# Attention in a two-layer decoder trunk: the product of transposed probabilities with V written as two matmuls of 64 stationary columns

## The chip, the cores and the metric

The kernel runs on one core of a Trainium2 chip. The metric is the device time of one execution in microseconds (us); the figure for the kernel before is the median of three executions.

## The reference

A trunk of two layers over 512 tokens of width 1024. Layer 0 mixes tokens with gated DeltaNet and RWKV-7 heads, layer 1 with native sparse attention of 16 query heads in 2 key/value groups, head size 64. Each mixer is followed by a squared-ReLU MLP with 4096 hidden units. The part that the change touches is the attention of layer 1; cut to that:

```python
sc = einsum('bghqd,bgnd->bghqn', qb, kc)                  # compressed branch
o_c = einsum('bghqn,bgnd->bghqd', masked_softmax(sc, ...), vc)
...
ss = einsum('bghqd,bgqkd->bghqk', qb, ksel)               # selected blocks
p_s = masked_softmax(ss, (kpos <= t[:, None])[:, :, None])
o_s = einsum('bghqk,bgqkd->bghqd', p_s, vsel)
...
sw = einsum('bghqd,bgkd->bghqk', qb, kwb)                 # sliding window
p_w = masked_softmax(sw, wmask)
o_w = einsum('bghqk,bgkd->bghqd', p_w, vwb)
o = gb[..., 0:1] * o_c + gb[..., 1:2] * o_s + gb[..., 2:3] * o_w
```

With 512 tokens, 16 selected blocks of 64 tokens and a window of 512, the selected and the window branch are both plain causal attention over all 512 tokens, each with its own keys and values.

## The kernel before

All weights stream from HBM through a ring of four slots (`ring`). The program is a chain of stages on four engines, which meet between stages: input projection, chunked recurrence of layer 0 (`chunk_pe`), output projection, MLP, projection of layer 1, its preparation (`prep_pe`), compressed attention (`cmp_pe`), causal attention (`att_pe` and its partners), output projection, MLP. Most of TensorE's time goes to the projections and MLPs, written as three matmuls by `mm3` (L301 to L303).

The causal attention is cut into **units**. `UNITS` lists 16 of them for each pair of heads: head `hb` (2) x branch `b` (2: selected, window) x tile `i` of 128 queries (4). Eight pairs of heads make 128 units; `over_blocks` runs the first pair, then a loop over six, then the last. A unit of tile i reaches over k = i + 1 tiles of 128 keys, so k is 1, 2, 3, 4, 1, 2, ... in turn. A unit takes these steps:

- TensorE, `scores`: q times the high and the low part of K (L1835, L1836) and a matmul that adds the causal mask (L1837), into `bank[u % 4]`.
- VectorE: the negated row maximum, `nmax` (L1932).
- ScalarE: exp with that bias and the row sum, into `pb` (L1902).
- TensorE, `turn`: k transposes of 128x128 (L1848), into `bank[4 + u % 2]`.
- VectorE or ScalarE, `turned_out`: a copy to `pT` (L1886).
- TensorE, `values`: k matmuls with 128 columns of `pT` as the stationary and 64 columns of V (`f1`) as the moving operand, accumulated over the key tiles (L1859), into 64 columns of `bank[6 + hb]`.
- VectorE, `combine` (once in eight units): division by the sums, gates, addition into `yat`.

TensorE's order is written by hand in `block`: for each u the scores of unit u + 3 (`LEAD`), the transposes of unit u, the values of unit u - 2. After every eighth scores it waits for its own last matmul (L1841) to let GpSimd replace the queries in `qb`. In the last pair of heads the values of the last three units stand one behind the other.

```python
for k in range(i + 1):
    ins = pe.matmul(bank[6 + hb][:, c:c + HD], pT[:, u % 4, k * P:(k + 1) * P], f1[:, k, v0:v0 + HD],
                    start=(k == 0), stop=(k == i))
```

Operands there are 32-bit floats: the program has each such matmul once, and the trace has two records of it, each with a weight load of its own (320 matmuls at L1859, 640 records). The matmuls of L1835 to L1837 and the transposes have one record each.

One other place has matmuls of 64 stationary columns on alternating halves, in the recurrence of layer 0. There head h writes partitions 0 to 63 or 64 to 127 of `bank[6]`, by turns, with two matmuls for each head:

```python
for h in range(RH):
    p, r = h // 2, slice(64 * (h % 2), 64 * (h % 2) + 64)
    dst = bank[6][r, 64 * p:64 * p + 64]
    pe.matmul(dst, aT[:, p, m * P + r.start:m * P + r.stop], Ub[:, 64 * h:64 * h + 64], start=True, stop=False)
    ins = pe.matmul(dst, fT[:, KRB + p, PAD + m * P + r.start:PAD + m * P + r.stop], hv(fT, p, h), start=False, stop=True)
```

These are L895 and L896. The matmuls just ahead of them (L888, L889) and just behind (L813) have 128 stationary columns. A third kind, L1683 in `prep_pe`, has 64 stationary columns on the first half alone, and stands behind transposes of 128 columns (L1661).

Of the kernel before, what the change touches and what calls it, by code (L numbers as in the profile page):

```python
# [29 lines left out]
P = 128  # L30
# [12 lines left out]
QH, KG, HD = 16, 2, 64  # L43
# [102 lines left out]
def program(nc, wstream, x, pos, params, consts, rows, out):  # L146
    with ExitStack() as ctx:
        sems = {}

        def sem(name):  # L150
            if name not in sems:
                sems[name] = ctx.enter_context(nc.semaphore(name))
            return sems[name]

        def sb(name, shape, dt=F32, c=ctx):
            return c.enter_context(nc.sbuf_tensor(name, shape, dt))

        bank = [ctx.enter_context(nc.psum_tensor(f"bank{i}", [P, 512], F32)) for i in range(8)]
# [1277 lines left out]
        f1 = sb("f1", [P, NT, QW + 6 * KVW + 3 * QH], c=l1)  # L1436
# [41 lines left out]
        pT = sb("pT", [P, 4, T], c=l1c)  # L1478
# [323 lines left out]
        def over_blocks(eng, block, chain=None, links=0):  # L1802

            block(0, 0, True, False)
            with eng.Fori(0, NBLK - 2) as it:
                if chain:
                    chain.enter(it, links)
                block(it, 1, False, False)
                if chain:
                    chain.leave(NBLK - 2)  # L1810
            block(0, NBLK - 1, False, True)
# [11 lines left out]
        def att_pe(pe):  # L1823
            pe.sem_inc(sem("p_turned"), PB_FREE)
            pe.sem_inc(sem("pv_done"), PT_FREE)

            def scores(it, n0, u):
                hb, b, i = UNITS[u % NU]
                w = (i + 1) * P
                g, s = hb % KG, bank[u % 4]  # L1830
                if u % 8 == 0:
                    pe.wait_ge(sem("qb_in"), it * 2 + ((n0 + u) // 8 + 1))
                pe.wait_ge(sem("p_sb"), it * NU + (n0 + u + 1))
                q = qb[:, hb, i * P:(i + 1) * P]
                pe.matmul(s[:, 0:w], q, kH[:, b, g, 0:w], start=True, stop=False)  # L1835
                pe.matmul(s[:, 0:w], q, kL[:, b, g, 0:w], start=False, stop=False)  # L1836
                pe.matmul(s[:, i * P:w], msk[:, 0, :], msk[:, 1, :], start=False, stop=True).then_inc(sem("s_psum"), 1)  # L1837
                if u % 8 == 7:

                    pe.wait_ge(sem("s_psum"), it * NU + (n0 + u + 1))  # L1840
                    pe.sem_inc(sem("q_free"), 1)  # L1841

            def turn(it, n0, u):
                hb, b, i = UNITS[u]
                pe.wait_ge(sem("p_sb"), it * NU + (n0 + u + 1 + SC_FREE))
                pe.wait_ge(sem("pT_even" if u % 2 == 0 else "pT_odd"), it * (NU // 2) + ((n0 + u) // 2 + 1))
                for k in range(i + 1):
                    ins = pe.transpose(bank[4 + u % 2][:, k * P:(k + 1) * P], pb[:, u % 4, k * P:(k + 1) * P], ident)  # L1848
                ins.then_inc(sem("p_turned"), 1)

            def values(it, n0, u):
                hb, b, i = UNITS[u % NU]
                pe.wait_ge(sem("pT_even" if u % 2 == 0 else "pT_odd"), it * (NU // 2) + ((n0 + u) // 2 + 2))
                if u % 8 == 0:
                    pe.wait_ge(sem("combined"), it * 2 + ((n0 + u) // 8 + 1))
                v0 = (VS if b == 0 else VW) + (hb % KG) * HD
                c = (b * NT + i) * HD
                for k in range(i + 1):
                    ins = pe.matmul(bank[6 + hb][:, c:c + HD], pT[:, u % 4, k * P:(k + 1) * P], f1[:, k, v0:v0 + HD],  # L1859
                                    start=(k == 0), stop=(k == i))  # L1860
                ins.then_inc(sem("pv_done"), 1)

            def block(it, blk, first, last):
                n0 = blk * NU
                for u in range(NU):
                    if not last or u + LEAD < NU:
                        scores(it, n0, u + LEAD)
                    turn(it, n0, u)
                    if not first or u >= 2:
                        values(it, n0, u - 2)  # L1870
                if last:
                    values(it, n0, NU - 2)
                    values(it, n0, NU - 1)

            for u in range(LEAD):
                scores(0, 0, u)
            over_blocks(pe, block)
# [329 lines left out]
```

## Time and profile before

| what | value |
|---|---|
| median of three runs | 1819.51 us (1815.55 to 1821.46) |
| the profiled execution's own time | 1820.02 us |
| its span in the trace | 1818.2 us |
| TensorE matmuls (PE) busy | 1583.9 us, 87% |
| weight loads (PEld) busy | 1314.3 us, 72% |
| VectorE (DVE) busy | 881.8 us, 48% |
| ScalarE (ACT) busy | 660.5 us, 36% |
| GpSimd (POOL) busy | 118.6 us, 7% |
| L1859, the product with V | 640 records, 85.4 us |
| mean granted TensorE clock | 0.921 of full speed |

The span runs from the first to the last instruction. Records of matmuls overlap, because a matmul enters the array before the one ahead has left it: the distance between two starts tells what a matmul costs in a stream, and the recorded duration is longer. In a form such as `128*64 128x256` the first pair is the stationary operand (rows * columns), the second the moving one.

### The profile page before, as it was taken

The numbers are of one execution on the slowest core, as the hardware profiler recorded it, in microseconds if no ns is written. First come the engines' busy times: TensorE is split into PE (matmuls) and PEld (weight loads), VectorE is DVE, ScalarE is ACT, GpSimd is POOL, SyncE is SP. The second block draws the span as 40 slices with busy tenths as digits, with TensorE's granted clock in tenths as the row PEclk, the third lists the DMA queues.
The fourth block names the chain that finished last, engine by engine and source line by source line (L and its number), as shares of the span: only waits on it lengthen the run. The fifth ranks groups of instructions, "written<-read, shape, count | busy, mean of one in ns | idle before, by whom it ended". The sixth has DMA issues, their size and how long they took to land. (4 is left out here: it accounts for less than half of the span.)

```text
span 1818.2 us, 22725 instructions
## 1 busy us (share of the span) xinstructions
PE 1583.9 (87%) x8185; PEld 1314.3 (72%) x8185; DVE 881.8 (48%) x1347; ACT 660.5 (36%) x1215; POOL 118.6 (7%) x172
## 2 busy tenths in 40 slices
PE   3999987888948599999997896599998499999996
PEld 3888535777946488888885684489986388888885
DVE  3665334676573645324424425656663644324423
ACT  4333232444432434114412324346652534114421
POOL 0111002222140000000000000000100000000000
PEclk9999866999978699999998897699999699999999
DMA  5333000000014133323330231000003033333331
GB/s 185 93 103 94 0 1 1 1 1 1 1 58 162 35 104 104 102 84 99 111 95 32 93 93 60 34 1 0 0 1 116 18 111 93 94 103 93 107 91 47
DMA packets 32244, 119.16 MB, mean 66 GB/s; under 512 B 3616, under 2 KB 3616, under 8 KB 32032
## 3 DMA queue, kind: packets, MB, share of 16 engines
q1 hardware_dynamic: 29616, 109.10, 19.6%
q10 hardware_dynamic: 2544, 8.92, 1.3%
q8 instruction: 56, 0.92, 0.2%
q14 instruction: 28, 0.23, 0.0%
HBM read 115.91 MB, written 2.10 MB: 65 GB/s over the span
## 5 line engine op out<-in xcount | busy, mean ns | idle before, releaser
L294 DVE TENSOR_TENSOR wl_m<-ring,wh_m 128x1024 fp32r<-128x1024 f32 x144 | 176.5, 1226 | 224.8 <-ACT wh_m L286 223.4
L286 ACT ACTIVATE wh_m<-ring 128x1024 fp32r<-128x1024 f32 x144 | 152.8, 1061 | 276.4 <-PE bank L303 255.9
L301 PE MATMUL bank<-uh_m,wh_m 128*128 128x512 f32 x512 | 201.6, 394 | 12.5 <-DVEq L1401 10.6
L302 PE MATMUL bank<-ul_m,wh_m 128*128 128x512 f32 x512 | 201.0, 393 | 0.0
L303 PE MATMUL bank<-uh_m,wl_m 128*128 128x512 f32 x512 | 200.7, 392 | 0.0
L301 PE MATMUL bank<-wh_m,hh 128*128 128x512 f32 x512 | 199.2, 389 | 0.0
L302 PE MATMUL bank<-wl_m,hh 128*128 128x512 f32 x512 | 199.2, 389 | 0.0
L303 PE MATMUL bank<-wh_m,hl 128*128 128x512 f32 x512 | 199.2, 389 | 0.0
L1410 DVE TENSOR_TENSOR hraw<-hraw 128x512 f32<-128x512 f32 x64 | 44.3, 693 | 171.6 <-ACT hraw L1388 171.6
L301 PEld LDWEIGHTS bank<-uh_m,wh_m 128*128 128x128 f32 x512 | 97.2, 190 | 34.2 <-POOLq L258 5.7
L1388 ACT ACTIVATE hraw<-bank 128x512 f32<-128x512 f32 x64 | 38.2, 597 | 222.5 <-PE bank L303 222.5
L303 PEld LDWEIGHTS bank<-uh_m,wl_m 128*128 128x128 f32 x512 | 97.2, 190 | 20.5
L302 PEld LDWEIGHTS bank<-ul_m,wh_m 128*128 128x128 f32 x512 | 97.3, 190 | 20.2
L301 PEld LDWEIGHTS bank<-wh_m,hh 128*128 128x128 f32 x512 | 96.1, 188 | 20.0
L303 PEld LDWEIGHTS bank<-wh_m,hl 128*128 128x128 f32 x512 | 96.1, 188 | 20.0
L302 PEld LDWEIGHTS bank<-wl_m,hh 128*128 128x128 f32 x512 | 96.1, 188 | 19.9
L320 PE MATMUL bank<-con,utok 128*128 128x128 f32 x128 | 30.1, 423 | 74.8 <-DVE utok L357 74.8
L301 PE MATMUL bank<-uh,wh 128*128 128x512 f32 x216 | 85.2, 394 | 5.4 <-DVEq L446 5.4
L1902 ACT ACTIVATE pb<-bank,nmax 128x128 f32<-128x128 f32 (+3 forms) x128 | 67.4, 526 | 60.8 <-DVE nmax L1932 60.7
L1932 DVE TENSOR_REDUCE nmax<-bank 128x1 f32<-128x128 f32 (+3 forms) x128 | 61.2, 488 | 50.8 <-PE bank L1837 49.4
L1859 PE MATMUL bank<-f,pT 128*128 128x64 f32 x640 | 85.4, 265 | 0.0
L302 PE MATMUL bank<-ul,wh 128*128 128x512 f32 x216 | 85.0, 394 | 0.0
(381 smaller groups left out, 2956.7 us busy)
## 6 DMA issues: line engine op xcount, KB each, us to landing
ring<-in_wstream_dram SPq DMA_DIRECT2D x200, 512.0 KB, 3.6
rowbuf<-in_rows_dram ACTq DMA_DIRECT2D x6, 512.0 KB, 7.4
xres<-in_x_dram SPq DMA_DIRECT2D x1, 2048.0 KB, 12.1
xres<-in_x_dram ACTq DMA_DIRECT2D x1, 2048.0 KB, 7.7
out_dram<-xres ACTq DMA_DIRECT2D x4, 512.0 KB, 3.2
prerow<-in_rows_dram ACTq DMA_DIRECT2D x3, 512.0 KB, 8.5
con<-in_consts_dram SPq DMA_DIRECT2D x1, 1127.5 KB, 7.4
par<-in_params_dram SPq DMA_DIRECT2D x1, 955.5 KB, 13.9
```

The source lines that it names most:

```text
L286: a.sig(a.e.activation(dn[2][:, c % RING, :], slot(c), ACT.Copy), sem("w_hi"), it * per + c + 1)
L294: v.sig(v.e.tensor_tensor(dn[3][:, c % RING, :], slot(c), dn[2][:, c % RING, :].bitcast(F32), ALU.subtract), sem("w_lo"), it * per + c + 1)
L301: pe.matmul(out, lh, rh, start=start, stop=False)
L302: pe.matmul(out, lh, rl, start=False, stop=False)
L303: return pe.matmul(out, ll, rh, start=False, stop=stop)
L320: ins = pe.transpose(bank[2 * i + k // 4][:, (k % 4) * P:(k % 4 + 1) * P], ut[:, i % 2, k * P:(k + 1) * P], ident)
L1388: a.sig(e.activation(hraw[:, s % 2, :], bank[s % 4][:, :], ACT.Relu), sem("relu_done"), it * HF + (hb + s + 1))
L1410: v.sig(e.tensor_tensor(h, h, h, ALU.mult), sem("h_sq"), it * HF + (hb + s + 1))
L1859: ins = pe.matmul(bank[6 + hb][:, c:c + HD], pT[:, u % 4, k * P:(k + 1) * P], f1[:, k, v0:v0 + HD], start=(k == 0), stop=(k == i))
L1902: e.activation(pb[:, u % 4, 0:w], bank[u % 4][:, 0:w], ACT.Exp, bias=nmax[:, u:u + 1], accum_out=rsum[:, u:u + 1]).then_inc(sem("p_sb"), 1)
L1932: e.tensor_reduce(nmax[:, u:u + 1], bank[u % 4][:, 0:w], AX.X, ALU.max, negate=True).then_inc(sem("s_max"), 1)
```

## The change

```diff
@@ -1856,8 +1856,9 @@
                 v0 = (VS if b == 0 else VW) + (hb % KG) * HD
                 c = (b * NT + i) * HD
                 for k in range(i + 1):
-                    ins = pe.matmul(bank[6 + hb][:, c:c + HD], pT[:, u % 4, k * P:(k + 1) * P], f1[:, k, v0:v0 + HD],
-                                    start=(k == 0), stop=(k == i))
+                    for r in (0, 64):
+                        ins = pe.matmul(bank[6 + hb][r:r + 64, c:c + HD], pT[:, u % 4, k * P + r:k * P + r + 64], f1[:, k, v0:v0 + HD],
+                                        start=(k == 0), stop=(k == i))
                 ins.then_inc(sem("pv_done"), 1)
```

Each matmul at L1859 becomes two, at L1860 of the new file: the first takes the first 64 queries of the tile as its stationary columns and writes partitions 0 to 63, the second the other 64 and writes partitions 64 to 127. Both move the same 64 columns of V. For k key tiles the two halves alternate k times. The semaphore is still raised once per unit, by the last matmul.

On TensorE, in the loop over pairs of heads, two successive units with k = 4 and k = 1 in `values` (a pair such as 128x64 is output partitions x columns; `f` is V):

```order
 L1848 MATMUL bank<-con,pb 128x128 x2
-L1859 MATMUL bank<-f,pT 128x64 x4
+L1860 MATMUL bank<-f,pT 64x64 x8
 L1835 MATMUL bank<-kH,qb 128x256
 L1836 MATMUL bank<-kL,qb 128x256
 L1837 MATMUL bank<-msk 128x128
 L1848 MATMUL bank<-con,pb 128x128 x3
-L1859 MATMUL bank<-f,pT 128x64
+L1860 MATMUL bank<-f,pT 64x64 x2
 L1835 MATMUL bank<-kH,qb 128x384
 L1836 MATMUL bank<-kL,qb 128x384
```

Nothing moves against anything else: at each unit the matmuls of half width stand where those of full width stood, between the transposes of one unit and the scores of another.

## Rows read from the trace of the kernel before

**Rows 1.** The page: share of the span by engine.
```profile
PE 1583.9 (87%) x8185; PEld 1314.3 (72%) x8185; DVE 881.8 (48%) x1347; ACT 660.5 (36%) x1215; POOL 118.6 (7%) x172
```

**Rows 2.** Busy time, granted clock, DMA by stretch: layer 0's recurrence, the attention.
```profile
core 0: us, PE busy (x) PEld busy (x) DVE busy (x) ACT busy (x) POOL busy (x), PEclk, DMA share, GB/s
310.00:515.00 205.00, 185.87 (x1567) 169.15 (x1568) 127.77 (x276) 89.13 (x244) 40.48 (x74) 1.00 0.01 2
1215.00:1355.00 140.00, 135.08 (x1140) 130.09 (x1138) 92.97 (x230) 84.91 (x271) 11.64 (x24) 1.00 0.00 0
```

**Rows 3.** Waits of TensorE's matmuls, 1215 to 1355 us: in total, times, longest.
```profile
PE bank L1848 <- PE bank L1837: 4.9, 13, 0.4
```

**Rows 4.** Groups of L1859 and L1848: durations ns min/median/max, first and last start us.
```profile
L1859 PE MATMUL bank<-f,pT x640: 222/275/276, 1198.2 to 1361.0; 128*128 128x64 f32 x160
L1848 PE MATMUL bank<-con,pb x320: 270/273/435, 1195.8 to 1359.1; 128*128 128x128 f32 x160
```

**Rows 5.** Timeline of weight loads (start us, us, operation), attention, four units' values.
```profile
1269.02 0.97 PEld L1859 LDWEIGHTS bank<-f,pT 128*128 128x128 f32 x8
1269.91 0.19 PEld L1835 LDWEIGHTS bank<-kH,qb 128*128 128x128 f32 x1
...
1270.56 0.30 PEld L1859 LDWEIGHTS bank<-f,pT 128*128 128x128 f32 x2
1270.78 0.19 PEld L1835 LDWEIGHTS bank<-kH,qb 128*128 128x128 f32 x1
...
1271.63 0.53 PEld L1859 LDWEIGHTS bank<-f,pT 128*128 128x128 f32 x4
1272.08 0.19 PEld L1835 LDWEIGHTS bank<-kH,qb 128*128 128x128 f32 x1
```

**Rows 6.** Timeline of matmuls over the same stretch: transposes, values, scores.
```profile
1271.30 0.60 PE L1848 MATMUL bank<-con,pb 128*128 128x128 f32 x4
1271.74 0.56 PE L1859 MATMUL bank<-f,pT 128*128 128x64 f32 x4
1272.10 0.48 PE L1835 MATMUL bank<-kH,qb 128*128 128x512 f32 x1
```

**Rows 7.** Timeline of matmuls, recurrence: from full width to halves (L895, L896), back.
```profile
361.87 0.39 PE L889 MATMUL bank<-fT,xres 128*128 128x64 f32 x2
362.19 0.34 PE L895 MATMUL bank<-Ub,aT 128*64 128x64 f32 x4
362.35 0.29 PE L896 MATMUL bank<-fT 128*64 128x64 f32 x4
362.47 0.33 PE L895 MATMUL bank<-Ub,aT 128*64 128x64 f32 x4
...
363.05 0.33 PE L896 MATMUL bank<-fT 128*64 128x64 f32 x4
363.32 0.84 PE L813 MATMUL bank<-Ti,Ac 128*128 128x128 f32 x5
```

**Rows 8.** Group of L896, 360 to 366 us: durations min/median/max.
```profile
L896 PE MATMUL bank<-fT x16: 222/222/223, 362.4 to 363.2; 128*64 128x64 f32 x16
```

**Rows 9.** Timelines at the transposes L1661 ahead of L1683: matmuls, then weight loads.
```profile
1129.07 1.04 PE L1661 MATMUL bank<-con,dupq 128*128 128x128 f32 x8
1130.03 1.08 PE L1683 MATMUL bank<-ring,XP 128*64 128x256 f32 x4
1130.03 0.84 PEld L1683 LDWEIGHTS bank<-ring,XP 128*64 128x64 f32 x5 [0.17 <-issue]
```

## The prediction

> **What bounds the kernel now.** I read the page first: matmuls fill 87% of the span, and no other engine comes near [rows 1]. Then the stretches. In the attention, matmuls are busy 135.08 of 140 us, VectorE 93, ScalarE 85, DMA nothing, and TensorE's clock is granted in full [rows 2]. Then the waits: in those 140 us TensorE stands still 4.9 us in all, always for its own mask matmul, at the hand-over of the queries that comes once in eight units [rows 3]. So the attention stage lasts as long as TensorE's own stream of instructions, and a microsecond that the change takes out of that stream or puts into it is a microsecond of the kernel. The product with V is the largest group of it, 640 records [rows 4].
>
> The recorded durations don't tell what this group costs, since records overlap. The starts do. From the first weight load of a unit's values to the weight load of the next scores it is 0.22 us for one key tile, 0.45 for two, 0.89 for four [rows 5]. That is 0.223 us for a matmul of the program, at every k. It also says that the seams cost nothing today: the load for the values begins while the last transpose is still being streamed. The four transposes' group ends at 1271.90, the last of them lasted 0.273 [rows 4, 6], so it began at 1271.63, and at 1271.63 the values' load begins too [rows 5].
>
> **Removed.** 320 matmuls of the program at 0.223 us: 71.4 us.
>
> **Added: the halves in a stream.** The trace has this very form elsewhere. L895 and L896 have 64 stationary columns, 64 moving ones, 128 rows and the two output halves by turns. After the first group their rows of four records begin 0.12 us apart: from 362.35 to 363.05 there are six steps, 0.70 us, so 0.117 us for four records [rows 7]. Four records is what one old matmul becomes (two halves, two records each). A single record alone is recorded as 0.222 us long [rows 8]; one record every 0.029 us can only be had because the two halves work side by side. So the new stream costs 320 x 0.117 = 37.4 us, and the split by itself gains **34.0 us** (0.106 for each of 320).
>
> **Added: the seams.** What speaks against the change is in the same rows. Where the width changes from 128 to 64 columns, nothing overlaps. L889's last record ends at 361.87 + 0.39 = 362.26 and L895 begins at 362.19, 0.07 before that end [rows 7]. Behind transposes, as in the attention, it is the same: L1661 ends at 1130.11, and L1683's weight load and matmul begin at 1130.03, 0.08 before that end, with 0.17 us in which the loads stood still [rows 9]. A transpose is recorded as 0.273 us long [rows 4], so the values' first load will begin 0.20 us after the start of the last transpose, where it now begins with it. **Entry: 0.20 us.** On the way back, the whole piece from L895's start to L813's, 362.19 to 363.32, is 1.13 us for 32 records, and eight times 0.117 is 0.94 of that [rows 7]; the remaining **0.19 us** is the ramp at the start and the drain at the end. The lower bound on it is the drain alone: the last record of L896 ends at 363.38, was 0.222 long [rows 8] and so began at 363.16, 0.16 before L813. I take 0.17, between 0.16 and 0.19 and nearer the bound, since units here have one to four key tiles and the piece of 32 records has more places to lose time in. Entry and exit together 0.37 us, bounds 0.36 and 0.39.
>
> The Trainium skill has this as a rule: in "TensorEngine Tiling (Array Packing)", section "Tiling Modes", changing the tiling mode (not merely the tile) drains TensorE. By that rule alone, without a price, both seams are exposed; the trace agrees with it at every change of width (0.07 to 0.08 us before the recorded end of the matmul ahead).
>
> How often: `values` is called 128 times, and but for the last three calls each stands between transposes and scores, which have 128 columns. That makes 126 pairs of seams, 126 x 0.37 = **46.6 us** (45.4 to 49.1).
>
> **Nothing else.** Per unit the sum is 0.37 - 0.106 k: +0.26, +0.16, +0.05 and -0.05 us for k = 1, 2, 3, 4. No unit gets longer by more than 0.26 us, in a stage where the other engines idle a third of the time and wait for TensorE. They stay hidden. The written-out code grows by 120 matmuls (40 in each of the three blocks); no wait for code stands among TensorE's waits [rows 3], and I cost it at nothing. The semaphore is raised as often as before.
>
> **The sum.** -34.0 + 46.6 = **+12.6 us** (bounds +11.4 and +15.1). Against the profiled execution's 1820.0 us that is 1832.6; the median of the runs shown is 0.5 lower, so I say **1832 us** for the median. 0.3%, or 5.5 us, is about what a measurement of this kernel can tell from no change.
>
> **Rivals.**
> *A. The seams are hidden (faster).* The place is the load of the first half behind the last transpose, and the load of the scores behind the last half. If these overlap as all loads of the attention do now [rows 5, 6], only the gain is left: 1820 - 34 = 1786 us. It decides at a price of 34.0 / 126 = 0.27 us for a pair of seams; below that the kernel gets faster. With only the entry exposed it would be -34 + 25 = -9, 1811 us. For it: a wait for transposed probabilities might cover a seam. Against: TensorE hardly waits there [rows 3], and both kinds of seam are seen at 0.07 to 0.08 us before a recorded end [rows 7, 9].
> *B. The halves don't run side by side (much slower).* In rows 7 each half gets four records in turn, here two; if a half had to wait for the other, a record would cost twice 0.029, four of them 0.234 us, about the old 0.223. Then the gain becomes a loss of 3.5 us and the seams stand whole: 1820 + 3.5 + 46.6 = 1870 us. If only a switch of key tile lost something, say the 0.04 us by which the first step of rows 7 (0.16) exceeds the later ones, there are 192 of those: 8 us more, 1840. For it: the order is finer. Against: in rows 7 the sides change 7 times without a visible step.
> The Trainium skill speaks for B too: "TensorE: Matmul & The Clock Gate", section on row and column tiling, says that weight loads overlap matmuls in flight only where the row groups differ, and both halves here use all rows; the trace disagrees, with its 0.117 us for four such records, and I follow the trace.
> *C. The clock.* With TensorE draining twice a unit the grant could fall from 2.4 GHz to 1.2. Ten microseconds at half speed would add about 5. Against: the recurrence kept the full grant over 205 us with matmuls busy 186 [rows 2], with drains like these in it. A small chance, at the top of the range.
> *D. The change does nothing to the time.* That needs gain and seams to cancel, a price near 0.27, which no row shows.
>
> **How the numbers follow.** Forecast (seams at 0.36 to 0.39, side by side): 0.72. B with a partial loss, 1838 to 1848: 0.09; B whole: 0.03; C: 0.03. A, one or both seams hidden: 0.08. D: 0.05. Slower by over 0.3%: 0.87; within 0.3%: 0.06; faster: 0.07. The range reaches from 1824, where a pair of seams costs 0.30, to 1843, which takes in the key-tile loss and most of B's partial cases.
>
> **What would show it.** Right: the records of the product double to 1280; from a unit's first load of values to the next scores' load about 0.29 us at k = 1 and 0.64 at k = 4 (now 0.22 and 0.89); that first load 0.20 us after the start of the last transpose; four records every 0.12 us inside; the attention stage 12 to 13 us longer, clock still 1.00, every other stage the same. Wrong: a stage that gets shorter (A), four records in over 0.2 us (B), a clock under 1.00 in the attention (C), or new waits of TensorE for VectorE or ScalarE.

## The result and the profile after

The changed kernel takes **1828.02 us** (median of 6 runs, 1825.89 to 1830.28) where the kernel before takes 1818.62 (6 runs, 1815.42 to 1821.46): ratio 1.0052, 95% interval 1.0039 to 1.0065. It is 9.4 us slower; 12.6 were forecast.

The page of the changed kernel, to be held against [rows 1]: TensorE has 640 records more, and yet its weight loads are busy for less time.

```profile
PE 1589.6 (87%) x8825; PEld 1294.8 (71%) x8825; DVE 883.1 (48%) x1347; ACT 660.5 (36%) x1215; POOL 115.6 (6%) x172
```

The group of the product, now L1860 (durations ns min/median/max, first and last start us), against [rows 4]:

```profile
L1860 PE MATMUL bank<-f,pT x1280: 222/222/271, 1194.1 to 1365.7; 128*64 128x64 f32 x183
```

The stretch 1215 to 1355 us, against [rows 2], and TensorE's waits in it, against [rows 3]:

```profile
1215.00:1355.00 140.00, 135.14 (x1581) 107.43 (x1577) 89.67 (x218) 79.61 (x256) 8.88 (x24) 1.00 0.00 1
```
```profile
PE bank L1848 <- PE bank L1837: 4.9, 13, 0.4
```

The clock is still granted in full, and the one wait is the old one, to the tenth. The other engines have less to do in the same 140 us: the stage as a whole has become longer.

The timeline of the weight loads, against [rows 5] (start us, us, operation, in brackets the idle time before it), for k = 4, 1 and 2:

```profile
1269.39 0.55 PEld L1860 LDWEIGHTS bank<-f,pT 128*64 128x64 f32 x16 [0.17 <-issue]
1270.01 0.19 PEld L1835 LDWEIGHTS bank<-kH,qb 128*128 128x128 f32 x1
...
1270.85 0.20 PEld L1860 LDWEIGHTS bank<-f,pT 128*64 128x64 f32 x4 [0.17 <-issue]
1271.11 0.19 PEld L1835 LDWEIGHTS bank<-kH,qb 128*128 128x128 f32 x1
...
1272.16 0.31 PEld L1860 LDWEIGHTS bank<-f,pT 128*64 128x64 f32 x8 [0.17 <-issue]
1272.54 0.19 PEld L1835 LDWEIGHTS bank<-kH,qb 128*128 128x128 f32 x1
```

And of the matmuls, against [rows 6]:

```profile
1271.63 0.60 PE L1848 MATMUL bank<-con,pb 128*128 128x128 f32 x4
1272.16 0.45 PE L1860 MATMUL bank<-f,pT 128*64 128x64 f32 x8
```

From the first load of the values to the next scores' load it is now 0.26, 0.38 and 0.62 us for k = 1, 2 and 4 (before 0.22, 0.45, 0.89). Each key tile adds 0.12 in place of 0.22. But the loads stand still for 0.17 us ahead of 95 of the 128 products (for 0.12 at 1273.84, where a single transpose stands ahead). The four transposes end at 1271.63 + 0.60 = 1272.23, the last began 0.27 earlier, at 1271.96, and the product's load comes at 1272.16, 0.20 later; before, it came at the same moment.

Most of the difference lies in one stage. I take it from the first scores to the first transpose behind the stage, both from the first start in these groups (before, before, after, after):

```profile
L1835 PE MATMUL bank<-kH,qb x128: 305/420/667, 1193.6 to 1355.0; 128*128 128x128 f32 x32, 128*128 128x256 f32 x32, 128*128 128x384 f32 x32, 128*128 128x512 f32 x32
L1948 PE MATMUL bank<-con,yat x32: 272/272/328, 1363.5 to 1366.9; 128*128 128x128 f32 x32
```
```profile
L1835 PE MATMUL bank<-kH,qb x128: 326/441/659, 1189.4 to 1360.3; 128*128 128x128 f32 x32, 128*128 128x256 f32 x32, 128*128 128x384 f32 x32, 128*128 128x512 f32 x32
L1949 PE MATMUL bank<-con,yat x32: 272/349/449, 1368.1 to 1373.2; 128*128 128x128 f32 x32
```

The stage lasted 169.9 us before and lasts 178.7 now: **+8.8 us**, beside the 9.4 between the medians. The rest of the span was 1648.3 and 1645.5 us in these two traces, so the two spans themselves differ by 6.0; over all fourteen traces of this study the rest lies between 1643 and 1649, with no link to the edit. That is as wide as most effects below, so I read the stage first and the whole time second. Each stage is that of one trace. The clock does not disturb the comparison: over the stage the mean grant is 0.99 in every trace but g4's, where it is 0.93.

### The profile page after: what moved, and what is told of

Its sections match the earlier page's. It is cut to its first block and busy times, and to the rows that moved or that the text cites. A ratio compares the mean times of both kernels' runs of the same rounds, so it can differ in the third digit from the quotient of the medians.

```text
span 1824.2 us, 24005 instructions
## 1 busy us (share of the span) xinstructions
PE 1589.6 (87%) x8825; PEld 1294.8 (71%) x8825; DVE 883.1 (48%) x1347; ACT 660.5 (36%) x1215; POOL 115.6 (6%) x172
## 5 line engine op out<-in xcount | busy, mean ns | idle before, releaser
L303 PE MATMUL bank<-uh,wl 128*128 128x512 f32 x216 | 84.7, 392 | 0.0
```

What stands on the lines that cost most here:

```text
L303: return pe.matmul(out, ll, rh, start=False, stop=stop)
```

## Experiments

The stage by the same two groups, for every run. Each ratio is against the runs of the kernel before that were taken beside it; it can differ from the quotient of the medians by up to 0.0011.

| run | edit, against the changed kernel unless said | median us | ratio to before (95%) | stage us |
|---|---|---|---|---|
| before | | 1817 to 1819 | 1 | 169.9 |
| changed | | 1828.02 | 1.0052 (1.0039 to 1.0065) | 178.7 |
| e1 | halves in the outer loop | 1841.21 | 1.0126 (1.0108 to 1.0143) | 193.0 |
| e2 | both halves on the same partitions | 1861.59 | 1.0240 (1.0223 to 1.0257) | 215.7 |
| e3 | one half only | 1825.45 | 1.0038 (1.0023 to 1.0054) | 178.4 |
| e4 | quarters | 1822.21 | 1.0031 (1.0018 to 1.0044) | 176.7 |
| e5 | before, halves at k = 4 only | 1812.98 | 0.9975 (0.9965 to 0.9986) | 167.6 |
| g1 | before, products of 4 units gathered | 1820.67 | 1.0020 (1.0009 to 1.0031) | 173.0 |
| g2 | products of 2 units gathered | 1809.76 | 0.9952 (0.9935 to 0.9969) | 160.0 |
| g3 | products of 4 units gathered | 1806.74 | 0.9931 (0.9909 to 0.9953) | 157.2 |
| g4 | products of 8 units gathered, 8 pT | 1830.34 | 1.0065 (1.0045 to 1.0085) | 182.7 |
| h1 | before, without TensorE's own wait | 1813.30 | 0.9978 (0.9966 to 0.9991) | 165.4 |
| h2 | quarters, gathered by 2, no own wait | 1806.47 | 0.9939 (0.9917 to 0.9960) | 160.3 |
| h3 | halves, gathered by 4, no own wait | 1801.72 | 0.9911 (0.9893 to 0.9930) | 156.4 |

### Do the halves work side by side? e2 and e3

```diff
-    ins = pe.matmul(bank[6 + hb][r:r + 64, c:c + HD], pT[...], f1[...],
-                    start=(k == 0), stop=(k == i))
+    ins = pe.matmul(bank[6 + hb][0:64, c:c + HD], pT[...], f1[...],
+                    start=(k == 0 and r == 0), stop=(k == i and r == 64))
```

> The changed kernel with both matmuls of a pair writing partitions 0 to 63 of the bank (the output is then the sum of both halves' products there; the other 64 queries of a tile get nothing). As many records of the same form, but one half of the array does them all. Theory 1 (the gain comes from two halves working side by side, each at one record in 0.058 us): four records take 0.234 us in place of 0.117, so the piece is 0.35 + 0.234 k us, 320 times 0.117 more than the changed kernel: +37 us, 1865 us. Rival (records of 64 stationary columns are simply cheap, 0.029 us each, wherever they write): as the changed kernel, 1828 us.

```diff
-    for r in (0, 64):
+    for r in (0,):
```

> The changed kernel with the product for the first 64 queries of each tile alone (the other 64 are left out). Half the records, all on one half of the array, same number of seams. Theory 1 (side by side, each half limited by its own stream): the left-out half was free, the time is that of the changed kernel within 1 to 2 us, 1827 us; the piece is 0.34 + 0.117 k us. Rival (the records go through one after the other at 0.029 us): half of 37 us is saved, 1809 us.

Weight loads of e2 at k = 1 and 4, then of e3 at k = 1 and 4:

```profile
1272.03 0.31 PEld L1860 LDWEIGHTS bank<-f,pT 128*64 128x64 f32 x4 [0.17 <-issue]
1272.41 0.19 PEld L1835 LDWEIGHTS bank<-kH,qb 128*128 128x128 f32 x1
...
1276.47 1.01 PEld L1860 LDWEIGHTS bank<-f,pT 128*64 128x64 f32 x16 [0.17 <-issue]
1277.54 0.19 PEld L1835 LDWEIGHTS bank<-kH,qb 128*128 128x128 f32 x1
```
```profile
1276.30 0.54 PEld L1860 LDWEIGHTS bank<-f,pT 128*64 128x64 f32 x8 [0.17 <-issue]
1276.90 0.19 PEld L1835 LDWEIGHTS bank<-kH,qb 128*128 128x128 f32 x1
...
1277.74 0.19 PEld L1860 LDWEIGHTS bank<-f,pT 128*64 128x64 f32 x2 [0.17 <-issue]
1278.00 0.19 PEld L1835 LDWEIGHTS bank<-kH,qb 128*128 128x128 f32 x1
```

On one half, sixteen records need 1.07 us; on two halves they needed 0.62. From k = 1 (0.38) to k = 4 (1.07) each key tile adds 0.23 us, twice the 0.12 of the changed kernel, and the stage is 37.0 us longer than the changed kernel's, as expected (1861.59 us in all, where 1865 was expected). e3 has eight records where the changed kernel has sixteen (the other 64 queries of each tile get no product), and takes 0.60 for 0.62 us: the second half's work was free. Its stage is 178.4 us. So a record costs 0.058 us on its own half, and two halves share no part of that. Both rivals fall. With the second half left out, the kernel is still slower than before, although its stream is shorter: that points at the seams, which g2 and g3 below test.

### How near must they stand? e1

```diff
-    for k in range(i + 1):
-        for r in (0, 64):
+    for r in (0, 64):
+        for k in range(i + 1):
```

> The changed kernel with the two loops of the product exchanged: all key tiles of the first half of the queries, then all of the second half. Same matmuls, same seams, only the distance in the program between the two halves grows (from 2 records to 2k). Theory 1 (the halves run side by side because the second half's records start although earlier records of the first half still wait for their turn): as the changed kernel, the piece from the last transpose's start to the next scores' load 0.47, 0.58, 0.70, 0.82 us for k = 1 to 4, 1828 us. Rival (side by side only for records that stand next to each other): at k = 4 the halves run mostly one after the other, up to 0.06 us for each of up to 16 records, 0.35 us more at k = 4, 0.2 at k = 3, 0.1 at k = 2, none at k = 1: up to 0.65 us in four units, 32 times, 21 us, up to 1849 us.

Weight loads of e1 at k = 3, 4, 1 and 2:

```profile
1272.95 0.59 PEld L1860 LDWEIGHTS bank<-f,pT 128*64 128x64 f32 x12
1273.62 0.19 PEld L1835 LDWEIGHTS bank<-kH,qb 128*128 128x128 f32 x1
...
1274.34 0.83 PEld L1860 LDWEIGHTS bank<-f,pT 128*64 128x64 f32 x16 [0.17 <-issue]
1275.24 0.19 PEld L1835 LDWEIGHTS bank<-kH,qb 128*128 128x128 f32 x1
...
1277.39 0.32 PEld L1860 LDWEIGHTS bank<-f,pT 128*64 128x64 f32 x8 [0.17 <-issue]
1277.78 0.19 PEld L1835 LDWEIGHTS bank<-kH,qb 128*128 128x128 f32 x1
```

Neither theory as it stood. k = 2 is untouched (0.39 for 0.38), but k = 3 takes 0.67 where the key-tile step of 0.12 would give 0.50, and k = 4 takes 0.90 for 0.62. The starts of the single matmul records in the trace tell the rest. At k = 4 the first half's eight start at 1274.34, 1274.45 and then every 0.058 us, and the second half's first at 1274.63, 0.29 late, behind five of the eight. At k = 3 it is 0.17 late, behind three of six; at k = 2 0.01, behind one of four. Each time just three records of the first half were still waiting: the second half passed three here, and never more. The stage grew by 14.3 us over the changed kernel's, and 32 x (0.28 + 0.17 + 0.01) is 14.7. So the alternation in the change is needed, from three key tiles on.

### Is it the same with quarters? e4

```diff
-    for r in (0, 64):
-        ins = pe.matmul(bank[6 + hb][r:r + 64, c:c + HD], pT[:, u % 4, k * P + r:k * P + r + 64], ...
+    for r in (0, 32, 64, 96):
+        ins = pe.matmul(bank[6 + hb][r:r + 32, c:c + HD], pT[:, u % 4, k * P + r:k * P + r + 32], ...
```

> Four matmuls of 32 stationary columns in place of two of 64, on four quarters of the output partitions. Twice the records of the changed kernel. Theory 1 (each part of the array is limited by its own stream of 64 moving columns, 0.058 us a record, and the parts work side by side): a quarter has as many records in turn as a half had, 2k, so the time is unchanged, 1828 us within 2. Rival (the rate at which TensorE can take up records limits it, at 0.029 us a record): 8 records for an old matmul take 0.234 us, 37 us more, 1865 us. A value in between gives the rate: each 0.001 us per record over 0.0146 is 2.6 us.

```profile
1273.21 0.49 PEld L1860 LDWEIGHTS bank<-f,pT 128*32 128x32 f32 x32 [0.17 <-issue]
1273.80 0.19 PEld L1835 LDWEIGHTS bank<-kH,qb 128*128 128x128 f32 x1
```

32 records at k = 4 take 0.59 us, three hundredths less than 16. Each part is limited by its own stream, and the taking-up of records doesn't bind even at 0.59 / 32 = 0.018 us for each. Stage 176.7, 2.0 less than with halves, so theory 1 holds in the stage. The median, 1822.21, is 5.8 us under the 1828 expected, beyond the margin of 2; what is not in the stage is of the size by which the rest of the span differs between traces. The loads still stand 0.17 us ahead of the product.

### Do the seams cost it? g1, g2, g3, g4

```diff
-    if not first or u >= 2:
-        values(it, n0, u - 2)
+    if u % G == 1:
+        for v in range(u - (G + 1), u - 1):
+            if not first or v >= 0:
+                values(it, n0, v)
 if last:
-    values(it, n0, NU - 2)
-    values(it, n0, NU - 1)
+    for v in range(NU - G, NU):
+        values(it, n0, v)
```

G, here for the number that stands in each kernel, is 4 in g1 and g3, 2 in g2, 8 in g4. g1 has matmuls of full width. g4 also has `pT` with 8 buffers, `u % 8` where it is indexed, and `PT_FREE = 8`. In the alignment used, g1 gathers at u = 1, 5, 9, 13 the units u - 5 to u - 2.

> The kernel before, with the products of four units gathered: at every fourth unit the values of units u - 5 to u - 2, none at the others; matmuls of full width. A control: does the order by itself change anything? Both theories of the seams expect nothing, since at full width a seam is free (the next load starts with the last record's stream) and the number of matmuls is the same: 1818.6 us within 3. If it is slower, the gathered order makes TensorE wait for the copies to pT or for the exponentials; each such wait would show in the waits of its transposes.

> The changed kernel with the products of two units gathered: 64 pairs of seams in place of 126, same matmuls. Theory 1 (a pair of seams costs 0.35 us whatever stands in it): 62 fewer, 21.7 us less than the changed kernel, 1806 us, the attention stage 157 us (changed kernel 178.7, before 169.9). Rival (the extra time is not in the seams but in the halves' stream, so that it goes with the matmuls): no change, 1828 us.

> The changed kernel with the products of four units gathered: 32 pairs of seams. Theory 1: 94 fewer than in the changed kernel at 0.35 us, 32.9 us less, 1795 us, stage 146 us; the gain of 34 us is then kept but for 11 us. Rival 1 (the cost goes with the matmuls): 1828 us. Rival 2 (with TensorE 14% shorter in the stage, the chain scores, maximum, exponential, transposes, copy becomes the bound): the stage stays above 152 us and TensorE's transposes wait for ScalarE's pb.

> The changed kernel with the products of eight units gathered, and eight buffers pT in place of four: 16 pairs of seams. Theory 1: 16 fewer than with groups of four at 0.35 us, 5.6 us less, 1790 us, stage 140 us. Rival (VectorE and ScalarE, or the wait for buffers, limit it): no gain over groups of four, with waits of TensorE for ScalarE or VectorE in its place.

The timeline of g3: one group of products, then the place once in eight units where the transposes come late (the last row is a weight load):

```profile
1272.36 1.39 PE L1860 MATMUL bank<-f,pT 128*64 128x64 f32 x40
1273.68 0.38 PE L1835 MATMUL bank<-kH,qb 128*128 128x256 f32 x1
...
1278.90 0.22 PE L1837 MATMUL bank<-msk 128*128 128x128 f32 x1
1279.25 0.31 PEld L1848 LDWEIGHTS bank<-con,pb 128*128 128x128 f32 x3 [0.27 <-DVE pT L1889]
```

**The seams.** The gathered ten key tiles of four units take 1273.68 - 1272.36 = 1.32 us, ten times 0.117 and 0.15. One seam pair stands where there were four. The same matmuls, in the same number, now make the kernel faster than before: g2 by 0.48%, g3 by 0.69%. The rival that the cost goes with the matmuls is out.

**The control.** At full width the gathering gains nothing, and costs: g1's stage is 3.1 us longer than before's. Its own rows show where, first behind the hand-over of the queries, then at the same unit without one:

```profile
1273.93 0.33 PE L1848 MATMUL bank<-con,pb 128*128 128x128 f32 x1 [0.38 <-PE bank L1837]
1274.15 0.30 PE L1835 MATMUL bank<-kH,qb 128*128 128x128 f32 x1
...
1279.03 0.27 PE L1848 MATMUL bank<-con,pb 128*128 128x128 f32 x1
1279.05 0.31 PE L1835 MATMUL bank<-kH,qb 128*128 128x128 f32 x1
```

Behind the hand-over, scores start 0.22 us after the single transpose, elsewhere 0.02; in the old order a product stood between the two. Sixteen times 0.2 us is 3.2. In the loop a pair of heads, which has two hand-overs, takes 21.16 us from scores to scores where it took 20.76 before. What TensorE's queue does in those 0.2 us I have not separated.

**Where the rest went.** g2 was expected at 157 us and has 160.0: 18.7 of 21.7 us. It has the control's place too (1276.84 to 1277.06), and the control's 3.1 explains the gap. g3 has 157.2 for 146 (1806.74 us where 1795 was expected). There something else ends: its last two rows show 0.35 us from the mask matmul to the transposes, 0.06 elsewhere. The second rival of g3 was right that the stage stays over 152 us, but the wait is not the one it named: the releaser is VectorE's copy to `pT`, not ScalarE's `pb`. And it isn't spread over the groups: it comes once in eight units, 4.1 us after the start of VectorE's `combine`. VectorE does its work in the order written, and there `combine` and two row maxima stand ahead of the copy; the rows of h3 below show it. g4 has the same place, and dearer: the stage is 182.7 us where 140 was expected. Its waits of TensorE over 1190 to 1370 us, and its windows:

```profile
PE bank L1848 <- DVE pT L1889: 24.2, 15, 1.9
```
```profile
1215.00:1345.00 130.00, 107.70 (x1455) 95.16 (x1455) 80.87 (x191) 69.88 (x226) 8.17 (x22) 0.93 0.00 0
```

TensorE waits 24.2 us for VectorE's copies, is busy 108 of 130 us, and its clock is no longer granted in full (0.93, in g3 1.00), which costs on top; the two are not separated. While TensorE is in a group of eight, 3.07 us, VectorE gets no scores (idle for 2.58 us at 1275.35), and then `combine` still stands ahead of the next copy. One rival is open: with gathered products the copies of the units transposed just ahead of a group wait until the group frees their buffers (5.5 us in 16 waits in g3, 7.9 in 15 in g4), and g4 changed group and buffers at once. No run has more buffers at the same group.

### Where does a split pay? e5

```diff
-    for r in (0, 64):
-        ins = pe.matmul(bank[6 + hb][r:r + 64, ...], pT[:, u % 4, k * P + r:k * P + r + 64], ...
+    for r in ((0, 64) if i == 3 else (0,)):
+        n = 64 if i == 3 else P
+        ins = pe.matmul(bank[6 + hb][r:r + n, ...], pT[:, u % 4, k * P + r:k * P + r + n], ...
```

> The kernel before, with the split into halves only where a unit reaches over four key tiles (32 of 128 units); the others keep full width. Theory 1 (a pair of seams 0.35 us, gain 0.107 us per key tile, so a split pays from four tiles on): 0.816 in place of 0.893 us in 32 units, 2.5 us less than before, stage 167.4 us (before 169.9), 1815.5 us. Rival (a change of width costs something beyond the unit itself, in the scores behind it, say): the stage is not shorter than 169.9 us.

Stage 167.6 for 167.4 expected, 1812.98 us, 0.25% less than before. So a split pays at four key tiles, by about what the arithmetic of seams and stream gives (4 x 0.107 - 0.35), and nothing hidden is charged to the scores behind. That it loses at three (3 x 0.107 - 0.35 = -0.03) is the same arithmetic; no run tested it alone.

### TensorE's own wait, and a kernel that beats both: h1, h2, h3

```diff
 # TensorE, scores
-if u % 8 == 7:
-    pe.wait_ge(sem("s_psum"), it * NU + (n0 + u + 1))
-    pe.sem_inc(sem("q_free"), 1)
 # GpSimd, att_pool
-    g.e.wait_ge(sem("q_free"), it * 2 + h + 1)
+    g.e.wait_ge(sem("s_psum"), it * NU + 8 * (h + 1))
```

> The kernel before, without TensorE's own wait after each eighth scores: GpSimd waits for the count of finished scores (s_psum) itself. A control for the two runs below, and the price of the only wait that TensorE has in the stage: from the mask matmul to the next transposes 0.60 us there, 0.06 elsewhere, 0.54 us 16 times: 8.6 us less, 1809 us, stage 161 us, if TensorE alone bounds the stage. Rival (the wait gives ScalarE and VectorE time to catch up, which they then take elsewhere): less than half of it.

> Quarters, products of two units gathered, and without TensorE's own wait. If the three add up (from the stages measured: gathering by two 160.0, quarters 0.016 to 0.031 us a unit, some 2 us, the wait 16 x 0.54 and 0.19 behind it that gathering had brought, 11 us): stage 147 us, 1796 us. Rival (with TensorE this short, ScalarE and VectorE bound the stage): the stage stays over 152 us, and TensorE's transposes start late behind pb.

> Halves, products of four units gathered, and without TensorE's own wait. In the run with the wait the stage was 157.2 us where the seams' arithmetic gave 146, and transposes started late behind ScalarE's pb. Theory (ScalarE and VectorE cannot follow the uneven pace that groups of four give TensorE): taking away TensorE's wait gives little, the stage stays between 150 and 157 us. Rival (the 11 us were the wait and what stood behind it): 157.2 - 11 = 146 us, 1795 us.

This is h1's whole edit of the kernel before; h2 and h3 have it on top of their quarters or halves and their groups of 2 and 4.

h1: 4.5 us of 8.6, just over half, so the rival was nearly right. The weight loads of its transposes, 1215 to 1345 us, show a wait that the kernel before has not:

```profile
PEld bank L1844 <- DVE pT L1882: 3.4, 12, 0.3
```

It comes once in eight units, 4.1 to 4.2 us after VectorE's `combine` begins, and makes 3.4 of the 4.1 us that are missing. That the rest of the 4.1 has the same origin is not shown. h2: 160.3 where 147 was summed (1806.47 us for 1796); the three gains don't add up, and the stage stays over 152 as the rival said. h3: 156.4, within the 150 to 157 of the theory and 0.8 us under g3. TensorE's waits in h3, 1210 to 1340 us:

```profile
PE bank L1844 <- DVE pT L1885: 9.3, 13, 0.8
```

Its own wait is gone and one for VectorE's copies stands in its place, once in eight units as well. One of these places, VectorE first, then TensorE's mask matmul and the late transposes:

```profile
1260.01 0.19 DVE L1918 RECIPROCAL rsc<-rsum 128x8 f32<-128x8 f32 x1
1260.37 0.17 DVE L1919 TENSOR_TENSOR rsc<-rsc,gat 128x8 f32<-128x8 f32 x1 [0.16 <-DVE rsc L1918]
1260.57 0.69 DVE L1920 TENSOR_TENSOR om<-bank,rsc 128x512 f32<-128x512 f32 x1
1261.30 0.76 DVE L1922 TENSOR_TENSOR om<-om 128x256 f32<-128x256 f32 x1
1262.21 0.43 DVE L1924 TENSOR_TENSOR yat<-yat,om 128x256 f32 x1
1262.67 1.16 DVE L1931 TENSOR_REDUCE nmax<-bank 128x1 f32<-128x384 f32 x2
1263.74 0.28 DVE L1885 TENSOR_SCALAR pT<-bank 128x128 f32<-128x128 f32 x1
```
```profile
1263.12 0.22 PE L1837 MATMUL bank<-msk 128*128 128x128 f32 x1
1264.08 0.55 PE L1844 MATMUL bank<-con,pb 128*128 128x128 f32 x3 [0.73 <-DVE pT L1885]
```

`combine` (L1918 to L1924) takes 1260.01 to 1262.64, the two row maxima behind it end at 1263.83, and the copy, of one key tile only, runs from 1263.74 to 1264.02; the transposes' load starts at 1264.08. VectorE and ScalarE are not full: over these 130 us they are busy 97 and 83. So what TensorE waits for in h2 and h3 is, by these rows, a copy that stands behind `combine` in VectorE's order, and not the sum of VectorE's work. In h3 the transposes come 0.9 us late in 12 such places and less in two, some 12 us of the 19 between 156.4 and the 137 that the arithmetic of seams and wait would give (146 - 8.6). No run moved or cut up `combine`, so what that would give is open. h3 is the fastest kernel here: **1801.72 us**, ratio 0.9911 (0.9893 to 0.9930) to before, 26 us less than the changed kernel.

## Why the prediction was right, point by point

- **The bound.** TensorE's stream in the attention: right. Its only wait is the same 4.9 us, and the stage is 8.8 us longer, beside 9.4 between the medians.
- **Removed, 71.4 us, and the stream of halves, 37.4.** Right: each key tile adds 0.117 us in the changed kernel, and e2 and e3 show that this is two halves at 0.058 us a record each.
- **Entry, 0.20 us.** Right to the hundredth (1271.96 to 1272.16).
- **Ramp and exit, 0.17 us, bounds 0.16 and 0.19.** This is the term that was mis-sized. It is 0.26 - 0.117 = 0.14 to 0.15 us, below its lower bound. That bound was summed from rows rounded to 0.01 us: the single records behind [rows 7] start at 363.165 (the last of L896) and 363.317 (L813), 0.15 apart and not 0.16. The upper bound came from a piece of 32 records that loses time once inside. A pair of seams is 0.35 us and not 0.37; 126 pairs make that 2.5 us.
- **The sum.** +12.6 forecast, 126 x 0.35 - 34.0 = +10.1 by the measured pair, +8.8 in the stage, +9.4 in the medians. Inside the range, and slower as forecast; the stage alone grew less than the 12 to 13 us named as a sign, and the 0.29 and 0.64 us named for k = 1 and 4 are 0.26 and 0.62. The 1.3 us between 10.1 and 8.8 is what 0.01 us for each of 126 units comes to, the last digit of the rows; it stays open. In the loop one pair of heads, 16 units, takes 21.97 us from scores to scores where it took 20.76, +1.21 for 16 x 0.35 - 40 x 0.106 = +1.36.
- **Rival A, seams hidden.** Out: the loads stand 0.12 to 0.17 us ahead of each product. Its threshold of 0.27 us for a pair was sound: with one pair for two units (g2) the kernel is faster.
- **Rival B, halves not side by side.** Out for the order of the change; e2 shows its price, 37 us over the changed kernel. e1 shows a part of it as a real danger in another order. The rule of the Trainium skill ("TensorE: Matmul & The Clock Gate", section on row and column tiling), that loads pass matmuls in flight only at different row groups, doesn't hold for these column halves: 0.12 us for four records on two halves, 0.23 on one.
- **Rival C, the clock.** Out for the change (1.00 from 1215 to 1355 us), but seen in g4 (0.93), where TensorE waited for VectorE.

## What to carry to other kernels

Splitting these matmuls (32-bit, 128 stationary and 64 moving columns) into column halves nearly doubled their rate, 0.117 us for 0.223, but each pair of changes between full and half width costs 0.35 us here. So gather the narrow matmuls: the split paid at four key tiles in one stretch (gain 0.43 us against 0.35), by the same prices it loses below, and it turned from +0.5% to -0.7% when four units' products stood together. Then look at the engines that feed and empty the gathered stretch, and not at their busy share alone: here a copy of 0.28 us that TensorE needed stood behind 2.6 us of `combine` and two row maxima in VectorE's order, once in eight units, and with eight products gathered TensorE's waits for such copies (24.2 us) took back more than the seams had given.

## What the runs showed of the hardware that I had not expected

- The second half's records overtake waiting records of the first half, but only three (e1: 0.01 us late with 4 records per half, 0.17 with 6, 0.29 with 8, three of the first half waiting each time).
- Quarters run side by side as well as halves, 32 records in 0.59 us (e4), 0.018 us a record.
- Taking out a wait of the bounding engine (16 times 0.54 us by the rows) gave 4.5 us and not 8.6 (h1), since another wait, for a copy behind `combine`, grew in its place.
